# A two-block transformer on one core: a column mask inside a table of positions, GpSimd's weight splits behind the head norms, and turns ahead of weight waits

**Profile.** One profiled execution on the slowest core, in us unless ns is written; L12 is line 12 of the kernel. 1 busy time (PEld: TensorE's weight loads), 2 busy tenths in 40 slices (PEclk: granted clock), 3 DMA queues, 4 the chain that ended last, 5 costly groups with the idle time before them and its releaser, 6 DMA issues.

```text
span 1462.2 us, 21305 instructions
## 1 busy us (share of the span) xinstructions
PE 1406.9 (96%) x8232; PEld 1140.0 (78%) x8232; DVE 903.5 (62%) x1613; ACT 773.1 (53%) x1282; POOL 153.1 (10%) x199
## 2 busy tenths in 40 slices
PE   7999989999999999898999999999999989999998
PEld 6887767799887788776779988787777548777776
DVE  4555667666544455466966766568554665778665
ACT  5444786455433554587545554343556522543873
POOL 6041000000000000000000000000303360132220
PEclk9999999999999999999999999999999999999999
DMA  8784336697555665233679655463213101254100
GB/s 284 254 181 117 116 116 222 210 252 210 201 190 184 243 217 172 88 115 104 213 229 283 196 193 172 141 183 103 75 58 101 51 1 58 82 169 133 59 30 29
DMA packets 183843, 220.70 MB, mean 151 GB/s; under 512 B 6811, under 2 KB 103637, under 8 KB 183744
## 3 DMA queue, kind: packets, MB, share of 16 engines
q1 hardware_dynamic: 179376, 211.65, 46.4%
q0 software_dynamic: 3328, 7.69, 2.6%
q10 hardware_dynamic: 1040, 0.00, 0.0%
HBM read 216.31 MB, written 3.01 MB: 150 GB/s over the span
## 4 chain that ended last, share of the span: by engine, by line
PE 36%; DVE 10%; ACT 3%; issue 2%; DMA 1%; POOL 1%; SPq 0%; DVEq 0%; ACTq 0%
PE bank L633 9%; PE bank L635 9%; PE bank L634 9%; DVE w_low L1901 2%; PE bank L1149 2%; PE bank L1112 1%; PE bank L1125 1%; ACT w_high L1427 1%; DVE arena L2323 1%; DMA raw<-in_w_up 1%; PE bank L650 1%; PE bank L1284 1%; DMA raw<-in_w_ada 1%; DVE arena L2329 1%; DVE arena L2420 1%
## 5 line engine op out<-in xcount | busy, mean ns | idle before, releaser
L1901 DVE TENSOR_TENSOR w_low<-raw,w_high 128x1024 fp32r<-128x1024 f32 x344 | 413.1, 1213 | 294.9 <-ACT w_high L1427 292.6
L1427 ACT ACTIVATE w_high<-raw 128x1024 fp32r<-128x1024 f32 x352 | 364.9, 1046 | 323.0 <-PE bank L635 254.7
L633 PE MATMUL bank<-w_high,acts_r 128*128 128x512 f32 (+1 forms) x848 | 341.7, 403 | 19.3 <-DVE arena L2154 10.8
L635 PE MATMUL bank<-w_high,acts_r 128*128 128x512 f32 (+1 forms) x848 | 332.1, 392 | 0.0
L634 PE MATMUL bank<-w_low,acts_r 128*128 128x512 f32 (+1 forms) x848 | 331.6, 391 | 0.0
L633 PE MATMUL bank<-acts_r,w_high 128*128 128x256 f32 (+1 forms) x736 | 228.0, 310 | 1.4 <-DVE arena L2382 1.3
L635 PE MATMUL bank<-acts_r,w_low 128*128 128x256 f32 (+1 forms) x736 | 224.1, 304 | 0.0
L634 PE MATMUL bank<-acts_r,w_high 128*128 128x256 f32 (+1 forms) x736 | 223.8, 304 | 0.0
L633 PEld LDWEIGHTS bank<-w_high,acts_r 128*128 128x128 f32 x848 | 160.9, 190 | 66.9 <-DVE arena L2154 13.4
L635 PEld LDWEIGHTS bank<-w_high,acts_r 128*128 128x128 f32 x848 | 160.7, 190 | 37.1
L634 PEld LDWEIGHTS bank<-w_low,acts_r 128*128 128x128 f32 x848 | 161.3, 190 | 32.9 <-issue 0.2
(11 more groups left out here) (326 smaller groups left out, 1692.4 us busy)
## 6 DMA issues: line engine op xcount, KB each, us to landing
raw<-in_w_in SPq DMA_DIRECT2D x69, 1024.0 KB, 5.3
raw<-in_w_up SPq DMA_DIRECT2D x64, 512.0 KB, 6.9
raw<-in_w_down SPq DMA_DIRECT2D x32, 1024.0 KB, 5.0
raw<-in_w_ada SPq DMA_DIRECT2D x24, 1024.0 KB, 7.8
raw<-in_w_in SPq DMA_DIRECT2D x34, 512.0 KB, 5.2
raw<-in_w_o SPq DMA_DIRECT2D x8, 1024.0 KB, 8.0
raw<-in_w_out SPq DMA_DIRECT2D x8, 1024.0 KB, 5.1
raw<-in_w_out_c SPq DMA_DIRECT2D x4, 768.0 KB, 5.1
```

What stands on the lines that cost most here:

```text
L633: mm(o, lh, rh, start=start, stop=False)
L635: return mm(o, ll, rh, start=False, stop=stop)
L1427: run(A_(high, src, ACT.Copy), (high_ready, n + 1))
L1901: run(V.tensor_tensor(low, src, high.bitcast(F32), ALU.subtract), split_done(n))
```

**Timings so far.**

| what | value |
|---|---|
| median of three runs | 1466.4 us (1465.61 to 1467.47) |
| profiled execution, its own time / its span | 1464.02 us / 1462.2 us |
| TensorE busy | 1406.9 us, 96% |
| VectorE, ScalarE, GpSimd busy | 903.5, 773.1, 153.1 us |
| TensorE busy in 930 to 1015 us (into the first attention) | 81.42 of 85 us |
| in 1150 to 1275 us | 115.38 of 125 us |
| in 1275 to 1340 us | 61.94 of 65 us |
| in 1340 to 1430 us (the attention of layer 1) | 83.08 of 90 us |
| GpSimd: 64 table copies, L2692 | 18.64 us from 8.34 us |
| GpSimd: table store issued, L2694 | 27.29 us |
| GpSimd: 16 mask additions, L2806 | 13.51 us from 1288.33 us |
| GpSimd: first 3 splits of gate weights, L2819 | 8.01 us from 1340.44 us |

**Reference program.**

```python
def neighbourhood_attention(q, k, v, k_ctx, v_ctx, rpb):
    ...
    kr = min(NA_ROWS, rows)          # 4 of 8: every row of the grid
    kw = min(NA_COLS, GRID_W)        # 16 of 64 columns
    r0 = jnp.clip(r - kr // 2, 0, rows - kr)
    c0 = jnp.clip(col - kw // 2, 0, GRID_W - kw)
    ...
    rel_idx = ((key_r - r[:, None, None] + NA_ROWS - 1) * (2 * NA_COLS - 1)
               + (key_c - col[:, None, None] + NA_COLS - 1)).reshape(s, nk)
    ...
        s_loc = (jnp.einsum('bqhd,bqnhd->bhqn', q_blk, kg).astype(jnp.float32) * scale
                 + jnp.take(rpb_flat, ridx, axis=1)[None])
        s_ctx = jnp.einsum('bqhd,bchd->bhqc', q_blk, k_ctx).astype(jnp.float32) * scale
        p = jax.nn.softmax(jnp.concatenate([s_loc, s_ctx], axis=-1), axis=-1)
```

**Modification.** The table is filled with the mask value first, and only the 16 columns within reach are copied: one copy for the 49 middle columns, 15 for the rest; the mask, its load, its 16 additions and its semaphore go. GpSimd waits until the head norms of the layer-1 neighbourhood queries have ended before it splits gate weights. A turn inside a product comes before the wait for that step's weight quarter, and the turn of the context rows moves from step 4 to step 6. In the first attention four filler steps run ahead of the first scores, and VectorE takes the first features before the heads. In layer 1, ScalarE takes late heads before it rounds weights, and after the last late head bank 7 joins the attention banks.

```diff
 def part_of_tiles(...):
                 for k in steps:
                     key = slab + (k // 4, k // 2 % 2)
+                    if during:
+                        during(k)
                     if k % 2 == 0:
                         wh, wl = (... for w in split(*key))
-                    if during:
-                        during(k)
 ...
             def turn_context(k):
-                if k == 4:
+                if k == 6:
                     norm_transposes(8, xn3[:, TILES:T4], TILES, TILES, 2)
 ...
                 turn_joint_heads(j, b, ANY_BANK)
+            advance(filler, 4)
             attention2(0, filler, 8)
 ...
             def attention2(l, filler, per_pair):      # TensorE
+                attention_banks = [ATTENTION_BANKS]
 ...            # scores, second and values open their banks among attention_banks[0]
                 for i in range(PAIRS + 1):
+                    if l and i > max(late_heads[l]):
+                        attention_banks[0] = ATTENTION_BANKS + GATE_BANKS[2:]
 ...
             def attention2(l):                        # ScalarE
+                    if l and i in late_heads[l]:
+                        take_head_high(l, *late_heads[l][i], due=False)
                     if i < PAIRS:
                         splits.due("s", 2 + l, 2 * i + 1)
-                    if i in late_heads[l]:
+                    if l == 0 and i in late_heads[l]:
                         take_head_high(l, *late_heads[l][i], due=False)
 ...            # VectorE
+            take_features(0, ended_in[(2, "before")][0])
             for j, b in ((1, 0), (0, 0), (1, 1)):
                 take_head_low(0, j, b)
-            take_features(0, ended_in[(2, "before")][0])
             attention2(0)
 ...
             dve.wait_ge(bias_loaded, BIASES * 16)
-            dve.wait_ge(bias_masked, 1)
 ...            # GpSimd, at the start
-            run(G.memset(rel_pad[0:n, :], 0.0))
+            pool.dma_start(rel_own[0:n, :], A["nat_rpb_2"][0].rearrange("h r c -> (h r) c")).then_inc(rel_loaded, 16)
+            run(G.memset(rel_toep[0:n, :, :], NEG))
 ...
-            for c in range(GRID_W):
-                run(G.tensor_copy(rel_toep[0:n, c, :], rel_pad[0:n, GRID_W - 1 - c:2 * GRID_W - 1 - c]))
+            half = NA_COLS // 2
+            inner = GRID_W - NA_COLS + 1
+            band = rel_toep.rearrange("p c k -> p (c k)")[0:n, half * GRID_W:half * GRID_W + inner * (GRID_W + 1)]
+            middle = rel_own[0:n, half - 1:half - 1 + NA_COLS].unsqueeze(1).to_broadcast([n, inner, NA_COLS])
+            run(G.tensor_copy(band.rearrange("p (c k) -> p c k", k=GRID_W + 1)[:, :, 0:NA_COLS], middle))
+            for c in list(range(half)) + list(range(half + inner, GRID_W)):
+                c0 = 0 if c < half else GRID_W - NA_COLS
+                run(G.tensor_copy(rel_toep[0:n, c, c0:c0 + NA_COLS], rel_own[0:n, c0 - c + NA_COLS - 1:c0 - c + 2 * NA_COLS - 1]))
 ...            # GpSimd, in layer 1 of block 2
-            pool.dma_start(mask_n, C["mask_n"]).then_inc(bias_loaded, 16)
-            pool.wait_ge(bias_loaded, BIASES * 16)
-            for t in range(TILES):
-                for h in range(QH):
-                    b = rel_bias[:, t, h, :].rearrange("p (r c) -> p r c", r=ROWS)
-                    ins = G.tensor_tensor(b, b, mask_n.unsqueeze(1).to_broadcast([P, ROWS, GRID_W]), ALU.add)
-            ins.then_inc(bias_masked, 1)
-
+            pool.wait_ge(*heads_ready.at(1, 2))
             for q, n in enumerate(filter(of_last_gates, range(len(quarters)))):
```

More of the change, by code:

```diff
@@ L79 @@
 LATE = 2 + 5 + 1 + 2 + 6 + 4 + 5 + 2
-BIASES = ROWS + 2
+BIASES = ROWS + 1
 ADA = 3 * KD
@@ L116, in constants @@
     c["mask_w"] = np.concatenate([z, near0, near1, z], 1).astype(f)
[L117 to L120, removed]
     taps_at = np.concatenate([np.arange(0, SEQ, 2), np.arange(1, SEQ, 2)])
@@ L317, in two_blocks @@
         gate_log = carve(at, 2, 512)
-        rel_pad = carve([at[0] - 2 * GRID_W], 2 * GRID_W)
+        rel_own = carve([at[0] - 2 * GRID_W], REL_C)
         rel_toep = carve([qT_at + 2 * D], GRID_W, GRID_W)
@@ L399, in two_blocks @@
         mask_w = carve(at, TILES, SEQ)
-        mask_n = carve(at, GRID_W)
         no_mask = carve(at, SEQ)
@@ L484, in two_blocks @@
         pool_step = sem("pool_step")
-        bias_masked = sem("bias_masked")
         spectrum_ready = Signal(sem("spectrum_ready"), [(o, s, m) for o in range(2) for s in range(2) for m in range(2)])
@@ L1101, in scores @@
                                 pe.wait_ge(*emptied("heads", 1, j, b))
-                    o = [open_bank("s", 2 + l, u + side, among=ATTENTION_BANKS) for side in range(2)]
+                    o = [open_bank("s", 2 + l, u + side, among=attention_banks[0]) for side in range(2)]
                     for n, (qp, kp) in enumerate(((0, 0), (1, 0), (0, 1))):
@@ L1122, in second @@
                     pe.wait_ge(*probs_at(2 + l, u))
-                    o = open_bank("p", 2 + l, u, 0, among=ATTENTION_BANKS)
+                    o = open_bank("p", 2 + l, u, 0, among=attention_banks[0])
                     for n, _ in enumerate(blocks_of(u)):
@@ L1137, in values @@
                     pe.wait_ge(*pair_inverted.at(2 + l, i))
-                    o = open_bank("o", 2 + l, i, among=ATTENTION_BANKS)
+                    o = open_bank("o", 2 + l, i, among=attention_banks[0])
                     blocks = blocks_of(u)
@@ L2682, in _ @@
             n = QH * REL_R
-            run(G.memset(rel_pad[0:n, :], 0.0))
+            pool.dma_start(rel_own[0:n, :], A["nat_rpb_2"][0].rearrange("h r c -> (h r) c")).then_inc(rel_loaded, 16)
+            run(G.memset(rel_toep[0:n, :, :], NEG))
             run.settle()
-            pool.dma_start(rel_pad[0:n, GRID_W - NA_COLS:GRID_W - NA_COLS + REL_C],
-                           A["nat_rpb_2"][0].rearrange("h r c -> (h r) c")).then_inc(rel_loaded, 16)
             pool.wait_ge(rel_loaded, 16)
-            run(G.tensor_scalar(rel_pad[0:n, :], rel_pad[0:n, :], 1.0 / SCALE, None, ALU.mult))
+            run(G.tensor_scalar(rel_own[0:n, :], rel_own[0:n, :], 1.0 / SCALE, None, ALU.mult))
             run.settle()
-            for c in range(GRID_W):
-                run(G.tensor_copy(rel_toep[0:n, c, :], rel_pad[0:n, GRID_W - 1 - c:2 * GRID_W - 1 - c]))
+            half = NA_COLS // 2
[6 more added lines that the diff above has]
+                run(G.tensor_copy(rel_toep[0:n, c, c0:c0 + NA_COLS], rel_own[0:n, c0 - c + NA_COLS - 1:c0 - c + 2 * NA_COLS - 1]))
             run.settle()
```

**Outcome.** New time over old: 1.008, so slower.

| | before | changed |
|---|---|---|
| median | 1466.35 us (1465.61 to 1467.47) | 1478.18 us (1475.67 to 1479.76) |
| profiled execution, time / span | 1464.02 / 1462.2 us | 1475.67 / 1473.9 us |

The ratio is 1.008, with a 95% interval of 1.0068 to 1.0093: the change costs 11.8 us. The profiled execution of the changed kernel is the shortest of its four, with a mean granted clock of 0.987 over the whole run against 0.984 in the other three.

A forecast was written before the change was run, and what follows sets the result against it. The prediction took TensorE to bound block 2 (busy 1406.9 of 1462.2 us), so only its gaps could be won. Terms of 2.5, 2.5, 3, 2.5 and 2 us sum to 12.5, less 1.5: 1455.4 us, range 1451.5 to 1460.5.

The forecast's parts named there:

- four filler steps ahead of the scores and the earlier feature take cover most: 2.5 us: First attention of block 2: covers most of TensorE's 1.6 us wait for keys' low half and 1.3 us for a bank.
- a gap counts once: TensorE in block 2: busy 1406.9 of 1462.2 us, so the change can win only its gaps, each counted once.
- The turns ahead of the weight wait, the context's two steps later, 2.5 us: Turns inside products: moving them ahead of the weight wait removes 1.5 us, the later context turn 1.1 us; 2.5 us together.
- The mask additions taken off GpSimd, 3 us: From 1288.33 us: without GpSimd's 13.5 us of additions VectorE has about 3 us back, against TensorE's 3.1 us weight wait.
- GpSimd's splits held until the head norms end, 2.5 us: Layer-1 head norms: VectorE ready some 6 us sooner; removes 1.3 us before first scores, most of 1.6 us for head bank.
- Bank 7 joining the attention banks of layer 1, 2 us: Layer-1 attention after pair 5: takes perhaps two thirds of the 3.9 us that the values wait for banks; 2 us.
- I take off 1.5 us for gaps that reopen elsewhere: Whole kernel: 1.5 us taken off the 12.5 us sum of gains, for gaps reopening elsewhere.
- The strongest way to a slower end: Table's store about 12 us earlier, into first weight loads, plus first attention's new order: 1470 us; chance of slower 0.03.
- the new order in the first attention: First attention of block 2: with the earlier table store, costs more than all gaps give, 1470 us; chance of slower 0.03.

**Why the prediction was wrong.**

**The main cause.** The change took the kernel from 1466.4 to 1478.2 us, where I had forecast 1455.4, because of one line: four filler steps (half a feature group) ahead of the first scores. Added alone to the kernel before, it made 1498.7 us, 32.1 us more; taken out of the changed kernel, it left 1449.9 us, 28.3 us less. It shifts the groups by half a group against the pairs of the attention. A late head or a new group then asks for the PSUM bank of a group that ended in the pair just past (in the first pair: ahead of the attention), and VectorE takes such a group only at the end of the present pair, behind its maxima and a weight split. TensorE waited 3.90, 2.77, 5.64, 5.43 and 3.16 us in the changed kernel. With the four steps kept and four taken off the first pair's filler, which puts the groups back in phase, the kernel took 1452.5 us.

**The step that failed: "four filler steps ahead of the scores and the earlier feature take cover most: 2.5 us".** I priced the steps by the two waits that they would hide (1.6 us for the keys' low half, 1.3 us for a bank), as if filler could be moved freely, and did not follow which bank each later group and each late head would ask for. Both waits were hidden, and the stretch became 23.5 us longer: 18.9 us of gaps and 4.6 us beyond them, put down to slow clock. That a gap counts once, as I had written, failed with it. Even in phase the steps gained nothing, as 2.1 and 1.0 us of new bank waits took the place of the hidden ones. The earlier feature take gained nothing by itself either (without the steps the kernel took 1449.9 us with it and 1449.0 without); with the steps there it saved 6.1 us.

**The turns ahead of the weight wait, the context's two steps later, 2.5 us: right by the trace.** Both waits (1.5 and 1.1 us) are gone from it. No run put this edit back alone.

**The mask additions taken off GpSimd, 3 us: right by the trace.** The weight wait of 3.1 us is gone, and VectorE's first 128x32 operation in that norm takes 0.17 us for 0.71. No run put the mask additions back alone, so this rests on the traces.

**GpSimd's splits held until the head norms end, 2.5 us: right by the trace.** VectorE's multiplication takes 1.29 us for 5.71. The 1.3 us before the first scores of layer 1 are gone, and the 1.6 us of the single head bank are 0.6. No run put the held splits or the edit of ScalarE's order back, so the two are not separated. The Trainium skill ("SBUF — State Buffer", section "Who interferes with whom") says that a VectorE instruction with two SBUF inputs contends with a GpSimd instruction that reads SBUF, and one with at most one SBUF input does not, outside the faster modes; the trace agrees (5.71 us beside GpSimd and 1.29 without for two SBUF inputs, and an unchanged 0.69 us at 1367 in the kernel before for one from PSUM and one from SBUF). A 128x32 operation with a single SBUF input took 0.71 us beside GpSimd's additions and 0.17 without them; whether it ran in one of those faster modes no run shows.

**Bank 7 joining the attention banks of layer 1, 2 us: too small.** I gave it two thirds of 3.9 us, less a margin. All 4.6 us of the values' waits for VectorE went. Without the bank (and without the four steps) 3.9 us of them came back, and 3.4 us of time by the medians, 1453.3 for 1449.9 us.

**"I take off 1.5 us for gaps that reopen elsewhere": wrong in sign behind the first attention.** There the changed kernel is 13.5 us shorter (281.98 for 295.49), where my terms said 10. TensorE's waits there are 12.3 us shorter in sum (21.0 and 8.8 us). The rest, 1.2 us, was not followed up; slow clock behind the 3.1 us wait may be part of it (0.83 from 1300 to 1310 us before). Almost nothing was given back: one new wait of 0.3 us. Without the two edits at the first attention (the four steps and the earlier feature take) the kernel took 1449.0 us, 16.7 less than the 1465.7 us of before beside it.

**The strongest way to a slower end named the wrong part.** I had it that the table's store leaves 12 us earlier and disturbs the first weight loads. It did leave earlier (at 10.84 for 27.29 us), but TensorE stood at 778.11 us in the changed kernel where it stood at 778.14 before: it cost nothing that the profile shows. My 1470 us for that end also named "the new order in the first attention", without a mechanism and with a chance of 3% for slower. The loss was in that attention, but the new order of VectorE was not it.

**What stays open.** Between 780 and 900 us, where the change has no part, the profiled execution of before is some 2 us faster: 179 matmuls from 800 to 820 us against 172 in the changed kernel, at the same granted clock of 1.00. Of the six other kernels only the one without the four steps and bank 7 has 179 too. The first turned heads of block 2 start between 1000.65 and 1005.15 us in the profiled executions, the two with 179 matmuls first of all (1000.65 and 1000.96), and otherwise without relation to the edits. No run looks into it. It makes the profiled execution of before about 2 us better than those of most other kernels in these comparisons by position, and not in those by medians.

**What to carry to other kernels.**

Work that fills another loop's waits has a phase: before moving it by part of a unit, write down for each later request which buffer it takes, when that buffer's user ends and where in its program the engine that frees it does so. A shift of 2.8 us of work cost 28 us here, because five requests came to stand ahead of their releases. Try such a shift alone, and not beside edits whose gains (here 17 us) hide or outweigh it. The cost of a gap can be its length plus slow clock behind it.

**What the runs showed of the hardware.**

- Gaps of TensorE can cost more than their length. In the kernel before with the four steps alone, 22.4 us of added gaps came with 11.3 us more time beyond them, at a mean granted clock of 0.81 over 90 us (from 1002 us); in the changed kernel it was 18.9 and 4.6 us at 0.90 from 1000 to 1085 us. Part of this contrast is which execution was profiled: for the first kernel it was the slowest of four, for the changed one the fastest.
- Which gap brings slow clock is not told by its length alone. The gap of 3.16 us was followed by 1.00 in the changed kernel and by 0.50 from 1080 to 1085 us in the kernel before with the four steps. The kernel before itself had 0.52 in the 5 us from 1005 us, around waits of 1.56 and 1.26 us; the changed kernel without the four steps, which has the first of these waits but not the second, kept 1.00 there. The Trainium skill ("TensorE: Matmul & The Clock Gate", section "HAM oscillation — how this bites in real kernels") tells of a kernel that falls back to the slow clock at each wait for data; the traces here show slow clock behind some waits for a bank (0.52 from 1055 us, behind 5.43 us) and not behind others (1.00 behind 2.77 us).
- GpSimd's own operations were longer too when they met VectorE's: three splits took 8.01 us beside the head norm and 7.08 us behind it.
